# A hybrid decoder layer on one core: the remainder of four difference blocks, in seven units, on GpSimd and not on VectorE

## The chip, the cores and the metric

The kernel runs on one core of one Trainium2 chip. The engines are named as in the profile: PE (TensorE), PEld (its weight loads), DVE (VectorE), ACT (ScalarE), POOL (GpSimd) and SP (SyncE, which issues most DMAs here). The metric is the device time of one execution in microseconds (us). PSUM is the memory that the matmuls write, SBUF the one that everything else here lies in.

## The reference

One layer is computed for 528 prompt tokens (512 and 16 meta tokens) and 64 sample tokens. The part that matters here is the squared-ReLU MLP and the residual sum before the last norm:

```
u = rmsnorm(h, norm_mix_g[l]);  z = u @ w_in[l]                    # attention and RG-LRU follow
h = h + mixed @ w_out[l]
hid = jnp.square(jax.nn.relu(rmsnorm(h, norm_mlp_g[l]) @ w_up[l]))  # 2048 -> 8192
h = h + hid @ w_down[l]                                             # 8192 -> 2048
```

576 columns of tokens (without the 16 meta tokens) go through the MLP, as two halves of 288. All is float32.

## The kernel before

**Three products for one.** Each float32 operand is split into a high part (the value rounded to the type fp32r) and a low part (value minus high part), and a product is high x high + high x low + low x high. ACT makes the high parts by a copy, and DVE the low parts by a subtraction of two SBUF tiles.

**Units and quads.** The MLP is done in 71 units, `TILES2`: 32 for the up projection (units 0 to 31) and 39 for the down projection (32 to 70). A unit takes 2 x 2 blocks of weights, 2 x 2 blocks of activations for each "quad" in its window, and replaces 8 block products by 7 (Strassen-Winograd). So PE does seven products a unit, each 3 matmuls of 128x128 by 288 columns for every quad in the window. The window has 8 quads in the full units. The down projection works along diagonals, so its first units are short: unit 32 has one quad, unit 33 two, and so on until unit 39 has eight.

**A new quad.** In each unit from 32 to 62 the next quad is formed for the unit after it. SP loads it to `quad_in`; DVE forms four difference blocks (`quad_diff`, L1803 to L1809, into the single buffer `diff`); ACT and DVE make high and low part of three plain blocks (`quad_high` L1228, `quad_low` L1814), and then of the four difference blocks (`diff_high` L1232, `diff_low` L1819, 128 partitions x 1152 elements). The function of the change is `diff_low`. PE waits for it (`diff_lo`) ahead of product 3 of the next unit, and DVE ahead of the next `quad_diff`, which writes the `diff` buffer again.

**Weights.** Per unit there are seven weight operands of window x 128 columns. Four of them are sums of the loaded blocks, made by DVE (`w_sum`, L1841). For each, ACT makes the high part (`w_round`, L1246) and DVE the low part (`w_rest`, L1826), into three slots of `w_pair`, so that an operand can be made once the product three before it is done. PE waits for the low part of each.

**Evacuation.** DVE adds the seven products up: L1872, L1879, L1889, L1895 and L1905 read one PSUM bank and one SBUF tile, L1888 reads two SBUF tiles (`part` 1, which ACT's L1279 makes from product 4, and `part` 2). In the down projection ACT writes the running sums back to the banks first (`seed`, L1253).

**Order.** All engines' programs are written out by hand and run in order, with semaphores between them. On DVE one unit u reads: the low part of weight 3; `quad_diff`; L1872; weight 4; `quad_low`; weight 5; L1879; weight 6; `diff_low`; L1888; L1889; and then the weights 0 to 2 and the sums of the next unit, with L1895 and L1905 among them. POOL has no work in the MLP from the last norm's sums (`add_h`) until the end of the down projection, where it adds up squares (L1529) and scales outputs (L1536).

Of the kernel before, what the change touches and what calls it, by code (L numbers as in the profile page):

```python
# [31 lines left out]
F32 = mybir.dt.float32  # L32
F32R = mybir.dt.float32r
ALU = mybir.AluOpType
# [80 lines left out]
DEPTH = KT // 2  # L115
# [47 lines left out]
def stores_before(v):  # L163
    return sum(HOME[w] == HOME[v] for w in range(min(v, 2 * UP - 1)))
# [42 lines left out]
def hymba_layer(nc, weights, x_t, params, consts, rel_bias, onehot, gy_mask, w_gates, cache_kt, cache_v,  # L207
# [16 lines left out]
    def sb(name, shape, dt, offset):  # L224
        return nc.alloc_sbuf_tensor_at(name, [P] + shape, dt, offset=offset)
# [29 lines left out]
    quad = sb("quad", [QSLOTS, 2, 7, HW], F32R, quads_at)  # L255
    stage = sb("stage", [2, 4, HW], F32, stage_at)
    quad_in = sb("quad_in", [2, 4, HW], F32, stage_at + CB)
    diff = sb("diff", [4, HW], F32, stage_at + 3 * CB)
# [12 lines left out]
    def home(v):  # L271
        b = HOME[v]
        if b < 2:
            return stage[:, b, :, :]
        if b < 5:
            return ramp[:, b - 2, :, :]
        return fin[:, b - 5, :, :] if b < 8 else fin_b[:, b - 8, :, :]
# [64 lines left out]
    def sem(name):  # L342
        return ctx.enter_context(nc.semaphore(name))
# [85 lines left out]
    diff_hi = sem("diff_hi")  # L429
    diff_lo = sem("diff_lo")  # L430
# [60 lines left out]
    def quad_slot(n):  # L491
        return (DEPTH + n) % QSLOTS if n < DEPTH else (n - 1) % QSLOTS

    def quad_formed(v):
        if v == UP - 12:
            return DEPTH
        if UP <= v < 2 * UP - 1:
            return DEPTH + v - UP + 1
        return None

    def diff_formed(v):
        if v == UP - 1:
            return DEPTH + 1
        return None if v == UP else quad_formed(v)
# [856 lines left out]
    def _(pool):  # L1361
# [117 lines left out]
        for u in range(NU):  # L1479
# [6 lines left out]
            if kind == "prompt":  # L1486
                c0, n = META + i * P, P
            else:
                c0, n = TP + 32 * i, 32
# [12 lines left out]
        def add_h(m, slot):  # L1502
            pool.wait_ge(h_squared, m + 1)
            if isinstance(m, int) and m == 0:

                pool.wait_ge(sums_ready, 3)
                nc.gpsimd.tensor_copy(acc[:, META:T], sq[:, 0, META:T]).then_inc(h_added, 1)
            else:
                pool.wait_ge(h_added, m)
                nc.gpsimd.tensor_tensor(acc[:, META:T], acc[:, META:T], sq[:, slot, META:T], ALU.add).then_inc(h_added, 1)  # L1510
# [11 lines left out]
        add_h(KT - 2, 0)  # L1522
        add_h(KT - 1, 1)

        for f in range(1, 7):
            pool.wait_ge(fin_squared, f + 1)
            if f > 1:
                pool.wait_ge(fin_added, f - 1)
            nc.gpsimd.tensor_tensor(fin_acc[:, :, :], fin_acc[:, :, :], fin_sq[:, :, :], ALU.add).then_inc(fin_added, 1)  # L1529
# [10 lines left out]
    def _(dve):  # L1540
# [3 lines left out]
        def diagonals(n, features, cols=NORM_ALL, bank=7, at=nrm, dst=diag):  # L1544

            starts, rest = norm_blocks(cols)
            nb = len(starts)
            full = (nb - 1) * P
            root, var, r, a = (at[:, i, 0:nb] for i in range(4))
            dve.wait_ge(sums_ready, n + 1)  # L1550
            v.tensor_scalar(var, ps[:, bank, BANK - 8:BANK - 8 + nb], 1.0 / features, EPS, ALU.mult, ALU.add)\
                .then_inc(var_ready, 1)
            dve.wait_ge(var_ready, n + 1)
            dve.wait_ge(root_ready, n + 1)
            step(v.reciprocal(r, root))
            step(v.scalar_tensor_tensor(a, var, -0.5, r, ALU.mult, ALU.mult))
            step(v.tensor_tensor(a, a, r, ALU.mult))
            step(v.scalar_tensor_tensor(r, a, 1.5, r, ALU.add, ALU.mult))
            step(v.tensor_tensor(dst[:, full:full + rest], ident[:, P - rest:P], r[:, nb - 1:nb].to_broadcast([P, rest]),
                                 ALU.mult))  # L1560
            v.tensor_tensor(dst[:, 0:full].rearrange("p (b n) -> p b n", n=P),
                            ident.rearrange("p (o n) -> p o n", o=1).to_broadcast([P, nb - 1, P]),
                            r[:, 0:nb - 1].rearrange("p (b o) -> p b o", o=1).to_broadcast([P, nb - 1, P]),
                            ALU.mult).then_inc(diag_ready, 1)
# [233 lines left out]
        def quad_diff(n):  # L1798
            quad_wait(n)
            if n >= 1:  # L1800
                dve.wait_ge(diff_lo, n)
            x = quad_src(n)
            v.tensor_tensor(diff[:, 0:2, :], x[:, 0:3:2, :], x[:, 3:4, :].to_broadcast([P, 2, HW]), ALU.subtract)\  # L1803
                .then_inc(diff_ready, 1)
            dve.wait_ge(diff_ready, 3 * n + 1)
            v.scalar_tensor_tensor(diff[:, 2, :], diff[:, 1, :], -1.0, x[:, 0, :], ALU.mult, ALU.subtract)\
                .then_inc(diff_ready, 1)
            dve.wait_ge(diff_ready, 3 * n + 2)
            v.scalar_tensor_tensor(diff[:, 3, :], x[:, 1, :], -1.0, diff[:, 2, :], ALU.mult, ALU.subtract)\  # L1809
                .then_inc(diff_ready, 1)  # L1810

        def quad_low(n):
            dve.wait_ge(quad_hi, n + 1)
            v.tensor_tensor(quad[:, quad_slot(n), 1, 0:3, :], quad_src(n)[:, 0:3, :],  # L1814
                            quad[:, quad_slot(n), 0, 0:3, :].bitcast(F32), ALU.subtract).then_inc(quad_lo, 1)
# [6 lines left out]
        def w_rest(u, i):  # L1822
            if u >= TILES2:
                return
            dve.wait_ge(wh_ready, 7 * u + i + 1)
            v.tensor_tensor(w_half(u, i, 1), w_operand(u, i), w_half(u, i, 0).bitcast(F32), ALU.subtract).then_inc(wl_ready, 1)  # L1826
# [16 lines left out]
        def relu(u):  # L1843
            dve.wait_ge(evac, EV[u + 1])
            c = home(u)
            for h in range(2):
                ch, r = c[:, 2 * h:2 * h + 2, :], rb[:, META + h * HW:META + (h + 1) * HW]
                ins = v.scalar_tensor_tensor(ch, ch, 0.0, r.rearrange("p (o n) -> p o n", o=1).to_broadcast([P, 2, HW]),
                                             ALU.max, ALU.mult)
            ins.then_inc(relu_ready, 1)  # L1850
# [5 lines left out]
        def unit(u):  # L1856
            c = home(u)
            n, d = quad_formed(u), diff_formed(u)
            bank = [ps[:, i, 0:HW] for i in range(7)]
            w_rest(u, 3)  # L1860
            if 1 <= u <= UP:
                relu(u - 1)
            if d is not None:
                quad_diff(d)
            if u == 0:
                diagonals(3, D_MODEL)

            dve.wait_ge(prod_done, 7 * u + 2)
            dve.wait_ge(s1_ready, u + 1)
            if u < UP and u >= 2:  # L1870
                dve.wait_ge(home_stored[HOME[u]], 16 * stores_before(u))
            v.tensor_tensor(c[:, 0, :], bank[1], part[:, 0, :], ALU.add).then_inc(evac, 1)  # L1872
            w_rest(u, 4)
            if n is not None:
                quad_low(n)
            w_rest(u, 5)

            dve.wait_ge(prod_done, 7 * u + 4)
            v.tensor_tensor(part[:, 2, :], bank[3], part[:, 0, :], ALU.add).then_inc(evac, 1)  # L1879
            w_rest(u, 6)  # L1880
            if n is not None:
                diff_low(n)
            if u == 0:
                rb_half(0)

            dve.wait_ge(n5_ready, u + 1)
            dve.wait_ge(evac, EV[u] + 2)
            v.tensor_tensor(part[:, 3, :], part[:, 1, :], part[:, 2, :], ALU.subtract).then_inc(evac, 1)  # L1888
            v.tensor_tensor(c[:, 3, :], bank[2], part[:, 1, :], ALU.add).then_inc(evac, 1)  # L1889
            w_rest(u + 1, 0)  # L1890
            w_sum(u + 1, 0)

            dve.wait_ge(prod_done, 7 * u + 6)
            dve.wait_ge(evac, EV[u] + 3)
            v.tensor_tensor(c[:, 2, :], part[:, 3, :], bank[5], ALU.subtract).then_inc(evac, 1)  # L1895
            w_sum(u + 1, 1)
            w_rest(u + 1, 1)
            if EVACS[u] == 7:
                dve.wait_ge(evac, EV[u] + 5)
                v.tensor_tensor(c[:, 3, :], c[:, 3, :], c[:, 2, :], ALU.subtract).then_inc(evac, 1)  # L1900
            if u == 0:
                rb_half(1)

            dve.wait_ge(prod_done, 7 * u + 7)
            v.tensor_tensor(c[:, 1, :], part[:, 3, :], bank[6], ALU.subtract).then_inc(evac, 1)  # L1905
            w_sum(u + 1, 2)
            w_rest(u + 1, 2)
            w_sum(u + 1, 3)
# [52 lines left out]
        for u in range(TILES2):  # L1961
            unit(u)
# [146 lines left out]
```

## Time and profile before

| | |
|---|---|
| median of 3 runs | 2236.32 us (2235.08 to 2238.97) |
| profiled execution, its time | 2236.47 us |
| its span, first to last instruction | 2234.5 us |
| PE busy | 2114.9 us, 95% |
| DVE busy | 1572.9 us, 70% |
| ACT busy | 960.2 us, 43% |
| POOL busy | 346.1 us, 15% |
| mean granted clock of PE | 0.97 of full speed |
| chain that ended last | PE 87%, DVE 6% |

The units of the change lie between about 1447 and 1546 us of the span. Busy time is that of an engine's own instructions; the time of one instruction on DVE overlaps the end of the one before it, so the step from start to start is somewhat shorter than the duration.

### The profile page before, as it was taken

The numbers are of one execution on the slowest core, as the hardware profiler recorded it, in microseconds if no ns is written. First come the engines' busy times: TensorE is split into PE (matmuls) and PEld (weight loads), VectorE is DVE, ScalarE is ACT, GpSimd is POOL, SyncE is SP. The second block draws the span as 40 slices with busy tenths as digits, with TensorE's granted clock in tenths as the row PEclk, the third lists the DMA queues.
The fourth block names the chain that finished last, engine by engine and source line by source line (L and its number), as shares of the span: only waits on it lengthen the run. The fifth ranks groups of instructions, "written<-read, shape, count | busy, mean of one in ns | idle before, by whom it ended". The sixth has DMA issues, their size and how long they took to land.

```text
span 2234.5 us, 38636 instructions
## 1 busy us (share of the span) xinstructions
PE 2114.9 (95%) x15424; PEld 2077.7 (93%) x15424; DVE 1572.9 (70%) x1993; ACT 960.2 (43%) x1304; POOL 346.1 (15%) x232
## 2 busy tenths in 40 slices
PE   6899999989994999999999999979999999999985
PEld 6799999879994999999999999979999999999984
DVE  6667720464336777777778777789888888888765
ACT  5344421452224343434344434455555555555453
POOL 6244443465550000000000000000000000000012
PEclk9999999999996999999999999989999999999996
DMA  5322242223331233434343434256555555454512
GB/s 175 89 80 80 80 141 91 102 104 97 106 125 40 87 129 114 131 112 132 111 144 109 142 111 137 101 199 204 188 173 177 178 175 179 165 191 166 177 52 93
DMA packets 89144, 289.61 MB, mean 130 GB/s; under 512 B 10081, under 2 KB 19721, under 8 KB 88713
## 3 DMA queue, kind: packets, MB, share of 16 engines
q1 hardware_dynamic: 77888, 269.60, 35.7%
q10 hardware_dynamic: 11112, 17.99, 2.7%
q8 instruction: 103, 1.69, 0.3%
q14 instruction: 41, 0.33, 0.0%
HBM read 238.84 MB, written 50.68 MB: 130 GB/s over the span
## 4 chain that ended last, share of the span: by engine, by line
PE 87%; DVE 6%; issue 2%; POOL 1%; DMA 1%; ACT 1%; ACTq 0%; SPq 0%; POOLq 0%; DVEq 0%
PE ps L928 61%; PE ps L659 23%; DMA w_raw<-weights 1%; DVE w_pair L1826 1%; PE ps L710 1%; PE ps L685 1%; DVE quad L1819 0%; POOL w_lo L1371 0%; DVE stat L1738 0%; DVE probs L1737 0%; DVE blk L1841 0%; DVE diff L1803 0%; DVE quad L1814 0%; DMA blk<-w_mlp 0%; ACT w_pair L1246 0%
## 5 line engine op out<-in xcount | busy, mean ns | idle before, releaser
L928 PE MATMUL ps<-quad,w_pair 128*128 128x288 f32 x10752 | 1448.8, 297 | 64.2 <-DVE quad L1814 25.9
L928 PEld LDWEIGHTS ps<-quad,w_pair 128*128 128x128 f32 x10752 | 1438.2, 190 | 74.1 <-issue 36.1
L1246 ACT ACTIVATE w_pair<-blk 128x1024 fp32r<-128x1024 f32 (+7 forms) x426 | 414.3, 974 | 548.2 <-PE ps L928 385.4
L1826 DVE TENSOR_TENSOR w_pair<-blk,w_pair 128x1024 fp32r<-128x1024 f32 (+7 forms) x426 | 475.2, 1117 | 161.0 <-ACT w_pair L1246 153.8
L659 PE MATMUL ps<-act_hi,w_hi 128*128 128x288 f32 (+1 forms) x1408 | 309.2, 301 | 19.7 <-POOL w_lo L1371 9.9
L659 PE MATMUL ps<-act_lo,w_hi 128*128 128x288 f32 (+1 forms) x1408 | 305.6, 299 | 0.0
L659 PE MATMUL ps<-act_hi,w_lo 128*128 128x288 f32 (+1 forms) x1408 | 303.3, 297 | 0.0
L1371 POOL TENSOR_TENSOR w_lo<-w_raw,w_hi 128x1024 fp32r<-128x1024 f32 x87 | 219.6, 2530 | 214.4 <-ACT w_hi L968 209.1
L659 PEld LDWEIGHTS ps<-act_hi,w_hi 128*128 128x128 f32 x1408 | 229.5, 191 | 22.8 <-issue 11.8
L1529 POOL TENSOR_TENSOR fin_acc<-fin_acc,fin_sq 128x1152 f32<-128x1152 f32 x6 | 16.2, 2699 | 1497.6 <-ACT fin_sq L1334 1497.6
L659 PEld LDWEIGHTS ps<-act_lo,w_hi 128*128 128x128 f32 x1408 | 229.2, 190 | 0.0
L659 PEld LDWEIGHTS ps<-act_hi,w_lo 128*128 128x128 f32 x1408 | 228.3, 190 | 0.0
L968 ACT ACTIVATE w_hi<-w_raw 128x1024 fp32r<-128x1024 f32 x88 | 92.0, 1055 | 271.7 <-PE ps L659 200.1
L1841 DVE TENSOR_TENSOR blk<-blk 128x1024 f32<-128x1024 f32 (+7 forms) x142 | 158.6, 1117 | 7.4
L1826 DVE TENSOR_TENSOR w_pair<-w_t,w_pair 128x1024 fp32r<-128x1024 f32 (+4 forms) x71 | 81.3, 1145 | 13.7 <-ACT w_pair L1246 13.7
L1841 DVE TENSOR_TENSOR w_t<-blk 128x1024 f32<-128x1024 f32 (+4 forms) x71 | 79.1, 1114 | 2.6 <-DMA blk<-w_mlp 2.4
L1253 ACT ACTIVATE ps<-stage 128x288 f32<-128x288 f32 x120 | 47.4, 411 | 77.1 <-DVE stage L1905 64.5
L1841 DVE TENSOR_TENSOR blk<-w_t,blk 128x1024 f32<-128x1024 f32 (+4 forms) x71 | 79.2, 1115 | 0.0
L1279 ACT ACTIVATE part<-ps 128x288 f32<-128x288 f32 x71 | 29.2, 411 | 107.5 <-PE ps L928 107.5
L1246 ACT ACTIVATE w_pair<-w_t 128x1024 fp32r<-128x1024 f32 (+4 forms) x71 | 68.7, 968 | 0.0
L1888 DVE TENSOR_TENSOR part<-part 128x288 f32<-128x288 f32 x71 | 32.5, 458 | 50.5 <-ACT part L1279 49.8
L1879 DVE TENSOR_TENSOR part<-ps,part 128x288 f32<-128x288 f32 x71 | 32.4, 457 | 50.5 <-PE ps L928 50.3
(242 smaller groups left out, 1367.0 us busy)
## 6 DMA issues: line engine op xcount, KB each, us to landing
blk<-w_mlp SPq DMA_DIRECT2D x228, 512.0 KB, 4.5
w_raw<-weights SPq DMA_DIRECT2D x88, 512.0 KB, 3.4
hid_dram<-stage SPq DMA_DIRECT2D x32, 576.0 KB, 5.4
quad_in<-hid_dram SPq DMA_DIRECT2D x32, 576.0 KB, 5.1
stage<-h_dram SPq DMA_DIRECT2D x30, 576.0 KB, 3.7
h_dram<-stage SPq DMA_DIRECT2D x28, 576.0 KB, 2.8
x_raw<-x_t SPq DMA_DIRECT2D x8, 592.0 KB, 8.9
h_res<-x_t ACTq DMA_DIRECT2D x4, 1152.0 KB, 10.4
```

What stands on the lines that cost most here:

```text
L659: ins = nc.tensor.matmul(ps[:, 2 * buf + half, 0:width], w, act[:, kk, c0 + half * width:c0 + (half + 1) * width], start=first and part == ...
L685: ins = nc.tensor.matmul(ps[:, bank, BANK - 8 + t:BANK - 7 + t], part[:, c:c + P], ones[:, 0:1], start=j == 0, stop=j == len(parts) - 1)
L928: ins = nc.tensor.matmul(ps[:, i, 0:HW], w[:, k, :], quad[:, slot, lo, x, :], start=sow and k == 0 and step == 0, stop=k == n - 1 and step ...
L968: nc.scalar.activation(w_hi[:, slot, :, :], w_raw[:, slot % RAW, :].rearrange("p (k n) -> p k n", k=SLAB_K), ACT.Copy).then_inc(hi_ready, 1)
L1246: nc.scalar.activation(w_half(v, i, 0), w_operand(v, i), ACT.Copy).then_inc(wh_ready, 1)
L1253: nc.scalar.activation(ps[:, i, 0:HW], home(v)[:, {1: 0, 2: 3, 5: 2, 6: 1}[i], :], ACT.Copy, scale=1.0 if i in (1, 2) else -1.0).then_inc( ...
L1279: nc.scalar.activation(part[:, 1, :], ps[:, 4, 0:HW], ACT.Copy, scale=-1.0).then_inc(n5_ready, 1)
L1371: nc.gpsimd.tensor_tensor(w_lo[:, slot, :, :], w_raw[:, slot % RAW, :].rearrange("p (k n) -> p k n", k=SLAB_K), w_hi[:, slot, :, :].bitcas ...
L1826: v.tensor_tensor(w_half(u, i, 1), w_operand(u, i), w_half(u, i, 0).bitcast(F32), ALU.subtract).then_inc(wl_ready, 1)
L1841: v.tensor_tensor(dst, a, b, ALU.add).then_inc(w_summed, 1)
L1879: v.tensor_tensor(part[:, 2, :], bank[3], part[:, 0, :], ALU.add).then_inc(evac, 1)
L1888: v.tensor_tensor(part[:, 3, :], part[:, 1, :], part[:, 2, :], ALU.subtract).then_inc(evac, 1)
```

## The change

In units 32 to 38 (quads 9 to 15; `DEPTH` is 8) DVE no longer does `diff_low`. POOL does the same subtraction with the same operands, once ACT's `diff_high` has made the high part, and raises the same semaphore.

```diff
         add_h(KT - 2, 0)
         add_h(KT - 1, 1)
 
+        for n in range(DEPTH + 1, 2 * DEPTH):
+            pool.wait_ge(diff_hi, n + 1)
+            nc.gpsimd.tensor_tensor(quad[:, quad_slot(n), 1, 3:7, :], diff[:, :, :], quad[:, quad_slot(n), 0, 3:7, :].bitcast(F32),
+                                    ALU.subtract).then_inc(diff_lo, 1)
+
         for f in range(1, 7):
             pool.wait_ge(fin_squared, f + 1)
...
             w_rest(u, 6)
-            if n is not None:
+            if n is not None and not DEPTH < n < 2 * DEPTH:
                 diff_low(n)
```

On DVE, the middle of unit 34 (three quads, so weights of 384 columns; those of unit 35 have 512) reads before:

```order
L1814 TENSOR_TENSOR quad<-quad_in,quad 128x864
L1826 TENSOR_TENSOR w_pair<-blk,w_pair 128x384
L1879 TENSOR_TENSOR part<-ps,part 128x288
L1826 TENSOR_TENSOR w_pair<-blk,w_pair 128x384
L1819 TENSOR_TENSOR quad<-diff,quad 128x1152
L1888 TENSOR_TENSOR part<-part 128x288
L1889 TENSOR_TENSOR ramp<-ps,part 128x288
L1826 TENSOR_TENSOR w_pair<-blk,w_pair 128x512
```

The same place now, where all line numbers of DVE's program are five higher:

```order
L1819 TENSOR_TENSOR quad<-quad_in,quad 128x864
L1831 TENSOR_TENSOR w_pair<-blk,w_pair 128x384
L1884 TENSOR_TENSOR part<-ps,part 128x288
L1831 TENSOR_TENSOR w_pair<-blk,w_pair 128x384
L1893 TENSOR_TENSOR part<-part 128x288
L1894 TENSOR_TENSOR ramp<-ps,part 128x288
L1831 TENSOR_TENSOR w_pair<-blk,w_pair 128x512
```

One instruction of 128x1152 is gone between the low part of weight 6 and the sum of two `part` tiles, and nothing else has moved. POOL's program, at its place between the sums of the last norm (`acc`) and the squares at the end (`fin_acc`), reads now:

```order
L1510 TENSOR_TENSOR acc<-acc,sq 128x576 x2
L1527 TENSOR_TENSOR quad<-diff,quad 128x1152 x7
L1534 TENSOR_TENSOR fin_acc<-fin_acc,fin_sq 128x1152 x6
```

Seven instructions have come in, each behind a wait for ACT; before, the first and the last of these rows followed each other. The rows of PE, ACT and SP are unchanged.

## Rows read from the trace of the kernel before

**Rows 1.** The page: busy time of each engine, share, instructions.

```profile
PE 2114.9 (95%) x15424; PEld 2077.7 (93%) x15424; DVE 1572.9 (70%) x1993; ACT 960.2 (43%) x1304; POOL 346.1 (15%) x232
```

**Rows 2.** Busy time by stretch: units 33 to 39, and the kernel's end.

```profile
1455.00:1470.00 15.00, 9.58 (x43) 8.73 (x44) 10.09 (x23) 7.01 (x16) 0.00 (x0) 0.61 0.54 185
1470.00:1482.00 12.00, 9.35 (x63) 8.30 (x63) 11.28 (x22) 7.33 (x16) 0.00 (x0) 1.00 0.52 185
...
1512.00:1530.00 18.00, 17.20 (x129) 16.79 (x129) 16.85 (x25) 10.31 (x16) 0.00 (x0) 1.00 0.66 221
...
1550.00:1573.00 23.00, 23.00 (x176) 23.00 (x176) 20.68 (x25) 11.37 (x16) 0.00 (x0) 1.00 0.50 170
...
2170.00:2180.00 10.00, 7.18 (x42) 6.75 (x41) 5.89 (x12) 5.49 (x10) 2.64 (x1) 0.84 0.09 29
```

**Rows 3.** Waits, 1446 to 1550 us: total, times, longest.

```profile
ACT w_pair L1246 <- DMA blk<-w_mlp: 5.7, 3, 4.9
...
DVE w_t L1841 <- DMA blk<-w_mlp: 2.4, 1, 2.4
```

**Rows 4.** Timeline of DVE and ACT in unit 34: start, duration, instruction.

```profile
1478.09 0.55 DVE L1826 TENSOR_TENSOR w_pair<-blk,w_pair 128x384 fp32r<-128x384 f32 x1
1478.55 0.45 DVE L1879 TENSOR_TENSOR part<-ps,part 128x288 f32<-128x288 f32 x1
1478.92 0.55 DVE L1826 TENSOR_TENSOR w_pair<-blk,w_pair 128x384 fp32r<-128x384 f32 x1
1479.39 1.35 DVE L1819 TENSOR_TENSOR quad<-diff,quad 128x1152 fp32r<-128x1152 f32 x1
1480.66 0.45 DVE L1888 TENSOR_TENSOR part<-part 128x288 f32<-128x288 f32 x1
...
1487.98 0.75 DVE L1803 TENSOR_TENSOR diff<-quad_in 128x576 f32<-128x576 f32 x1
...
1477.00 1.15 ACT L1232 ACTIVATE quad<-diff 128x1152 fp32r<-128x1152 f32 x1
```

**Rows 5.** Timeline of DVE and POOL at once: projections, and the kernel's end.

```profile
2203.53 2.61 POOL L1529 TENSOR_TENSOR fin_acc<-fin_acc,fin_sq 128x1152 f32<-128x1152 f32 x1 [3.50 <-ACT fin_sq L1334]
...
2203.66 2.81 DVE L1900 TENSOR_TENSOR fin_b<-fin_b 128x288 f32<-128x288 f32 x1
...
122.50 2.37 POOL L1371 TENSOR_TENSOR w_lo<-w_raw,w_hi 128x1024 fp32r<-128x1024 f32 x1
...
123.93 0.76 DVE L1644 TENSOR_TENSOR gel<-ps,rb 128x576 f32<-128x576 f32 x1 [2.41 <-PE ps L659]
...
2142.94 2.99 POOL L1529 TENSOR_TENSOR fin_acc<-fin_acc,fin_sq 128x1152 f32<-128x1152 f32 x1 [1450.63 <-ACT fin_sq L1334]
...
2142.58 0.82 DVE L1841 TENSOR_TENSOR blk<-blk 128x640 f32<-128x640 f32 x1
```

**Rows 6.** Timeline of DVE and ACT in unit 33.

```profile
1466.88 0.42 DVE L1826 TENSOR_TENSOR w_pair<-blk,w_pair 128x256 fp32r<-128x256 f32 x1
...
1468.48 0.46 DVE L1888 TENSOR_TENSOR part<-part 128x288 f32<-128x288 f32 x1
...
1466.00 1.15 ACT L1232 ACTIVATE quad<-diff 128x1152 fp32r<-128x1152 f32 x1
1467.11 0.41 ACT L1279 ACTIVATE part<-ps 128x288 f32<-128x288 f32 x1
```

**Rows 7.** Timeline of DVE, ACT and PE, units 37 to 39.

```profile
1524.50 0.95 DVE L1826 TENSOR_TENSOR w_pair<-blk,w_pair 128x768 fp32r<-128x768 f32 x1
...
1526.63 0.46 DVE L1888 TENSOR_TENSOR part<-part 128x288 f32<-128x288 f32 x1
...
1553.71 1.23 DVE L1826 TENSOR_TENSOR w_pair<-blk,w_pair 128x1024 fp32r<-128x1024 f32 x1 [1.19 <-ACT w_pair L1246]
...
1523.66 1.15 ACT L1232 ACTIVATE quad<-diff 128x1152 fp32r<-128x1152 f32 x1
...
1535.70 104.55 PE L928 MATMUL ps<-quad,w_pair 128*128 128x288 f32 x791 [0.16 <-DVE w_pair L1826]
```

## The prediction, before the changed kernel was run

> **What bounds the kernel now.** I read four views. The page first: PE is busy 95% of the span, DVE 70%, POOL 15%, and in the whole stretch of the change POOL does nothing [rows 1]. By those averages DVE's work is free and POOL's is free too. The busy time by stretch says otherwise [rows 2]; the engine columns are PE, PEld, DVE, ACT and POOL. From 1470 to 1482 us (unit 34) DVE is busy 11.28 of 12 us and PE only 9.35: with three quads PE has little to multiply, but DVE has its fixed work. From 1512 to 1530 us it is 16.85 of 18 us for DVE and 17.20 for PE, nearly even, and from 1550 us, with full windows, PE is busy all of the time. So DVE sets the pace in units 33 to 36, both in 37, and PE from 38 on. Before that, in unit 32, the view of waits shows that ACT waited up to 4.9 us for a weight block from memory and DVE 2.4 us for another [rows 3]: there the DMAs end last. Third, the timeline of DVE, ACT and POOL, for what each subtraction stands beside.
>
> **What is removed.** Seven instructions of 128x1152 on DVE. In unit 34 the one of 1.35 us starts at 1479.39 and the next at 1480.66, so it costs 1.27 us of DVE's time [rows 4].
>
> **What is added, and what it does to DVE.** Seven subtractions on POOL, each from about the end of ACT's high part. Their length: POOL's addition of the same 128x1152 takes 2.61 us with nothing in its way [rows 5]. That is no cost by itself: in unit 34 ACT ends at 1478.15 us, POOL would end about 1481, and the next write to the difference buffer is at 1487.98 [rows 4]. PE needs the result no earlier than its product 3 of the next unit, which is about as late.
>
> The cost is in what the two engines share. At 2203.53 us POOL begins an addition of 2.61 us, which ends at 2206.14. At 2203.66 DVE begins a subtraction of 128x288 with both operands in SBUF, and it takes 2.81 us, until 2206.47 [rows 5]; the like of it takes 0.45 to 0.46 [rows 4, 6]. So it stood still while POOL ran and ended 0.33 us after it. The other direction: DVE's 128x640 addition runs from 2142.58 to 2143.40, POOL's starts at 2142.94 and takes 2.99 us instead of 2.61, ending 2.53 us after DVE's [rows 5]. So who comes first runs whole, and the other waits. A DVE instruction that reads PSUM and one SBUF tile does not wait: at 123.93 us such a one, 128x576, takes 0.76 us in the middle of a POOL subtraction that itself takes 2.37 [rows 5].
>
> The Trainium skill has this as a rule (SBUF — State Buffer, section "Who interferes with whom"): a DVE instruction with two SBUF inputs contends with a GpSimd one that reads SBUF, and the loser is blocked for the other's whole instruction. The trace agrees, with the 2.81 us. Its page Perfetto Trace Analysis, section "Optimizing Scalar/DVE Operations", says that a saturated DVE may be helped by moving work even to GPSIMD, but that the shared read port might spoil it. By the first half of that sentence alone the change would come out at the second rival's time below.
>
> DVE's program at this place is nearly all two-SBUF work: the low parts of weights, their sums, L1888. Only L1872, L1879, L1889, L1895 and L1905 read PSUM. So POOL's 2.6 us lie beside 0.4 to 0.5 us of DVE work that can run, and block the rest.
>
> **Unit by unit.** Two patterns.
>
> *Units 34 and 35.* ACT ends at 1478.15 while DVE runs the low part of weight 5 (1478.09 to 1478.64) [rows 4]. POOL waits for that, then holds the tiles for 2.5 us, until about 1481.15. DVE's L1879 reads PSUM and runs. The low part of weight 6, before at 1478.92 to 1479.47, now ends 0.55 less 0.13 after POOL, at about 1481.55 (0.13 is what the blocked 0.46 us instruction above saved, 0.33 being left). L1888 follows 0.08 us before that end, at 1481.5, where it stood at 1480.66. Net +0.85 us. Unit 35 has the same order of events; +0.85 again.
>
> *Units 33, 36, 37 and 38.* ACT ends when L1879 or the low part of weight 6 is running. In unit 33 it ends at 1467.15, DVE's weight 6 at 1467.30, and L1888 cannot start before ACT's L1279 ends at 1467.52 [rows 6]. POOL is first: from 1467.30 until 1469.8. L1888 then ends at 1470.1, before at 1468.94. Net +1.2. In unit 36 POOL and the low part of weight 6 become ready within a few hundredths of a us of each other; whichever goes first, both must pass before L1888, and the price is again about +1.2. In unit 37 ACT ends at 1524.81, weight 6 at 1525.45 [rows 7], POOL about 1527.95, L1888 at 1528.3 instead of 1527.09 (1526.63 and 0.46): +1.2, of which PE, nearly even with DVE here, passes on 1.1 (it waited only 0.16 us for DVE before product 2 of unit 38 [rows 7]; it has to wait now). In unit 38 the delay meets slack: PE starts product 2 of that unit at 1535.70 and runs 791 matmuls in 104.55 us without a gap, so product 2 of unit 39, after 5 x 21 and 2 x 24 matmuls, starts at about 1555.9; its weight is ready at 1554.94 [rows 7]. 1.0 of 1.2 us is absorbed, +0.2 is left.
>
> *Unit 32.* The low part of weight 6 would be up to 2.4 us late, the step net +1.1, but DVE and ACT wait 2.4 and 4.9 us for blocks there [rows 3]. Nothing. If that cover were gone it would cost 1.1 us more.
>
> **Where nothing absorbs it.** In units 33 to 36 DVE has no idle time but its wait for ACT's high part of a weight that DVE itself has just summed, and this moves along. The DMAs of weights start when a low part is done, so they move too. Behind unit 39 PE is without a gap and passes the delay to the end.
>
> **Sum.** 1.2 + 0.85 + 0.85 + 1.2 + 1.1 + 0.2 = 5.4 us. The profiled execution took 2236.47 us, 0.15 above the median of 2236.32; 2236.3 + 5.4 = **2241.7 us**, 0.24% slower.
>
> The bounds of the unknown cost, the price of one POOL subtraction in DVE's pace: from below -1.27 us, if it blocks nothing; from above 2.61 + 0.1 - 1.27 = +1.4, if nothing runs beside it.
>
> **The rivals.**
>
> *The blocking is there, but partly hidden.* DVE may get its next instruction in between more often than I think, or some of its delay may fall in time in which PE lags. For it: from unit 36 on PE has only 0.8 us of idle time in 18 [rows 2], so a delay shows at PE only beyond what it has. Against: that slack is already used up in the path. At half my price, +2.7: 2239.0 us, no measurable change.
>
> *The offload simply works.* POOL's subtraction blocks nothing, because DVE's instructions, back to back, leave it to wait. Then units 33, 34 and 35 give back 1.27 us each, unit 36 only PE's idle 0.8 us of 1512 to 1530 [rows 2], unit 37 the 0.16 [rows 7]: -4.8, so 2231.5 us. It decides from the point at which POOL costs DVE less than 1.27 us per instruction. Against it speaks the 2.81 us row; and POOL is ready in each unit where DVE has a PSUM operation next or waits for ACT, and needs but that opening.
>
> *PE's clock falls.* The granted clock was 0.61 on average from 1455 to 1470 us, after PE's waits for DMAs, and full from 1470 on, with PE busy 9.35 of 12 us [rows 2]. From 2170 to 2180, PE busy 7.18 of 10, it was 0.84 [rows 2]: part of that stretch was at the lower of its two levels, 1.2 against 2.4 GHz. The change takes PE's share in units 33 and 34 down by about a tenth. At the lower level the 63 matmuls of unit 34 would take 2 x 9.35 = 18.7 us, over six more than the 12 us there are. A fall, or a late return, for part of a unit would cost 3 to 6 us more: about 2246 us. The Trainium skill (TensorE: Matmul & The Clock Gate, section "What's actually happening") has the half-rate clock as the idle state, which activity releases.
>
> **How the numbers follow.** My forecast 0.60, with its own range 2239.5 to 2244; partly hidden 0.17; offload works 0.08; clock 0.13; 0.02 for else. The range reaches down to include the partly hidden case and leaves out the offload, and up to most of the clock's: 2236 to 2247. A measurement tells 0.2%, 4.5 us, from no change, so the border is at 2240.8: slower 0.48 of the forecast's 0.60 and the clock's 0.13, about 0.62; same 0.12 of the forecast, 0.17 and a little, 0.30; faster 0.08.
>
> **What would show it.** Seven POOL instructions of 2.5 to 3.1 us; under each a DVE instruction with two SBUF inputs that takes 1.5 to 3 us and ends 0.3 to 0.4 us after POOL; from unit 33's L1803 to unit 38's about 5 us more than before; PE's waits for the low parts of weights up by as much, its span from unit 40 on unchanged. Wrong it would be if DVE's durations stayed as they are (then 2231.5), if they grew but unit 39 began less than 3 us late, or if the granted clock in 1467 to 1510 us fell.

## The result, and the profile after

| | before | changed |
|---|---|---|
| median of 11 runs | 2236.09 us (2233.58 to 2238.97) | 2242.48 us (2240.14 to 2245.69) |
| ratio, 95% interval | | 1.0029 (1.0021 to 1.0037) |
| profiled execution's span | 2234.5 us | 2240.3 us |

The changed kernel is 0.29% slower, 6.4 us, where 5.4 were forecast.

First the page of the changed kernel: the busy times, and the group of POOL's new instructions with the mean length of one in ns and the idle time ahead of them.

```profile
PE 2118.3 (95%) x15424; PEld 2079.5 (93%) x15424; DVE 1577.7 (70%) x1986; ACT 959.9 (43%) x1304; POOL 366.1 (16%) x239
...
L1527 POOL TENSOR_TENSOR quad<-diff,quad 128x1152 fp32r<-128x1152 f32 x7 | 20.1, 2867 | 839.0 <-ACT quad L1232 839.0
```

DVE issues seven instructions fewer and is busy 4.8 us longer [rows 1]. Seven of 1.35 us are gone (9.5 us), so the ones that remain have grown by some 14 us. Next POOL, all seven in the timeline (start, duration):

```profile
1454.38 2.62 POOL L1527 TENSOR_TENSOR quad<-diff,quad 128x1152 fp32r<-128x1152 f32 x1 [759.93 <-ACT quad L1232]
1468.47 2.64 POOL L1527 TENSOR_TENSOR quad<-diff,quad 128x1152 fp32r<-128x1152 f32 x1 [11.47 <-ACT quad L1232]
1481.05 2.92 POOL L1527 TENSOR_TENSOR quad<-diff,quad 128x1152 fp32r<-128x1152 f32 x1 [9.94 <-ACT quad L1232]
1495.89 2.66 POOL L1527 TENSOR_TENSOR quad<-diff,quad 128x1152 fp32r<-128x1152 f32 x1 [11.92 <-ACT quad L1232]
1512.40 3.29 POOL L1527 TENSOR_TENSOR quad<-diff,quad 128x1152 fp32r<-128x1152 f32 x1 [13.85 <-ACT quad L1232]
1530.70 3.10 POOL L1527 TENSOR_TENSOR quad<-diff,quad 128x1152 fp32r<-128x1152 f32 x1 [15.02 <-ACT quad L1232]
1550.63 2.85 POOL L1527 TENSOR_TENSOR quad<-diff,quad 128x1152 fp32r<-128x1152 f32 x1 [16.83 <-ACT quad L1232]
```

And DVE in unit 34, the place of [rows 4], and in unit 36:

```profile
1480.91 0.55 DVE L1831 TENSOR_TENSOR w_pair<-blk,w_pair 128x384 fp32r<-128x384 f32 x1
1481.38 0.45 DVE L1884 TENSOR_TENSOR part<-ps,part 128x288 f32<-128x288 f32 x1
1481.74 2.64 DVE L1831 TENSOR_TENSOR w_pair<-blk,w_pair 128x384 fp32r<-128x384 f32 x1
1484.31 0.45 DVE L1893 TENSOR_TENSOR part<-part 128x288 f32<-128x288 f32 x1
...
1512.33 0.82 DVE L1831 TENSOR_TENSOR w_pair<-blk,w_pair 128x640 fp32r<-128x640 f32 x1
1513.23 2.77 DVE L1893 TENSOR_TENSOR part<-part 128x288 f32<-128x288 f32 x1
```

In unit 34 POOL starts at 1481.05, while the low part of weight 5 runs to 1481.46, and ends at 1483.97, 2.51 us after it. DVE's sum from PSUM takes its 0.45 us in the middle. The low part of weight 6, of the kind that took 0.55 [rows 4], takes 2.64 and ends at 1484.38, 0.41 us after POOL. Over the seven units the blocked instruction ends 0.15 to 0.55 us after POOL, and this time goes by its own length: 0.15 for one of 0.28 us (unit 32), 0.28 for 0.42 (33), 0.41 for 0.55 (34), 0.55 for 0.68 (35), 0.31 for 0.45 (36). So once POOL has ended it needs its own length less about 0.13 us. In unit 36 the low part of weight 6 comes 0.07 us ahead of POOL and runs whole; POOL's instruction takes 3.29 us, and the sum of the two `part` tiles is the blocked one, 2.77 instead of 0.45 us.

The profile does not name this wait. In the chain of waits of the changed kernel, unit 34 (start, us, what), the blocked time stands under "issue", and POOL is not in it:

```profile
1481.46 0.37 DVE part L1884
1481.83 0.06 DVE w_pair L1831
1481.89 2.42 issue
1484.31 0.45 DVE part L1893
```

Where the 6.4 us arise is read off one event that every unit has, DVE's first difference of the new quad (L1803, now L1808). The table has its start in both timelines, the later start, and by how much that grew over the unit just ended:

| unit | before | changed | later by | grown in the unit before | forecast |
|---|---|---|---|---|---|
| 33 | 1462.86 | 1464.78 | 1.92 | | |
| 34 | 1474.63 | 1477.45 | 2.82 | 33: 0.90 | 1.2 |
| 35 | 1487.98 | 1491.62 | 3.64 | 34: 0.82 | 0.85 |
| 36 | 1502.90 | 1507.51 | 4.61 | 35: 0.97 | 0.85 |
| 37 | 1519.40 | 1525.22 | 5.82 | 36: 1.21 | 1.2 |
| 38 | 1537.48 | 1544.51 | 7.03 | 37: 1.21 | 1.1 |
| 42 | 1622.66 | 1630.08 | 7.42 | 38 to 41: 0.39 | 0.2 |

By unit 42 PE is the bound in both kernels, and a DVE instruction there that waits for PE (L1879, now L1884) is later by the same amount, 7.41 us (1636.36 against 1628.95).

Units 33 to 41 lose 5.5 us, where the forecast's sum was 5.4. The 1.9 us that the changed kernel is late at unit 33 are not the change's: at the last ReLU, before any changed instruction, it is 2.4 us late already (1449.42 against 1447.04), most of it from the first 130 us of the kernel. Unit 32, with its waits for memory, takes back 0.46. At the other end 1.5 us are given back: in the busy time by stretch, 16 us among the last short units have a granted clock of 0.89 in the kernel before (first row) and 1.00 in the changed one. This is not the change's either: the trace of e6, which gives POOL nothing, shows 1.00 at this place too (2155 to 2171 us).

```profile
2156.00:2172.00 16.00, 14.20 (x94) 13.76 (x93) 9.91 (x19) 9.11 (x18) 2.70 (x1) 0.89 0.14 41
```

```profile
2163.00:2179.00 16.00, 13.48 (x99) 12.86 (x98) 11.14 (x22) 10.20 (x19) 2.71 (x1) 1.00 0.14 43
```

So the spans differ by 5.8 us, 5.0 of it in the place of the change. The medians differ by 6.4, with an interval from 4.7 to 8.3, so the 5.0 lies within it.

### The profile page after: what moved, and what is told of

Same layout as the page of the kernel before. It is cut to its first block, busy times and chain, and to the rows that moved or that the text cites. A ratio compares the mean times of both kernels' runs of the same rounds, so it can differ in the third digit from the quotient of the medians.

```text
span 2240.3 us, 38636 instructions
## 1 busy us (share of the span) xinstructions
PE 2118.3 (95%) x15424; PEld 2079.5 (93%) x15424; DVE 1577.7 (70%) x1986; ACT 959.9 (43%) x1304; POOL 366.1 (16%) x239
## 4 chain that ended last, share of the span: by engine, by line
PE 86%; DVE 6%; issue 3%; POOL 1%; DMA 1%; ACT 1%; ACTq 0%; SPq 0%; POOLq 0%; DVEq 0%
PE ps L928 61%; PE ps L659 23%; DMA w_raw<-weights 1%; DVE w_pair L1831 1%; PE ps L710 1%; PE ps L685 1%; POOL w_lo L1371 0%; DVE part L1893 0%; DVE stat L1743 0%; DVE probs L1742 0%; DVE blk L1846 0%; DVE w_t L1846 0%; DVE diff L1808 0%; DMA blk<-w_mlp 0%; ACT w_pair L1246 0%
## 5 line engine op out<-in xcount | busy, mean ns | idle before, releaser
L1831 DVE TENSOR_TENSOR w_pair<-blk,w_pair 128x1024 fp32r<-128x1024 f32 (+7 forms) x426 | 484.3, 1138 | 160.4 <-ACT w_pair L1246 153.2
L1527 POOL TENSOR_TENSOR quad<-diff,quad 128x1152 fp32r<-128x1152 f32 x7 | 20.1, 2867 | 839.0 <-ACT quad L1232 839.0
L1893 DVE TENSOR_TENSOR part<-part 128x288 f32<-128x288 f32 x71 | 38.5, 542 | 50.7 <-ACT part L1279 49.9
```

## The experiments

Each was timed beside the kernel before. "Local" is the delay of PE grown between the last ReLU (1447.04 us in the trace before) and the full units, each from one trace. It is read at L1803 in unit 42, as above, but for e4, e6 and e7: there DVE's program in the full units is another, so that L1803 stands elsewhere beside PE's work, and an instruction that waits for PE is compared instead (L1879 in unit 42 for e6 and e7; for e4 see there).

| run | what | median us | ratio, 95% interval | local us |
|---|---|---|---|---|
| the change | | 2242.48 | 1.0029 (1.0021 to 1.0037) | +5.0 |
| e1_one_column | POOL's instruction has one column | 2232.26 | 0.9982 (0.9973 to 0.9991) | -5.0 |
| e2_write_only | POOL writes zeros, reads nothing | 2231.32 | 0.9981 (0.9972 to 0.9990) | -4.8 |
| e3_extra | kernel before, POOL's work on top | 2247.90 | 1.0057 (1.0044 to 1.0071) | +11.8 |
| e4_full_units | in the 23 full units instead | 2235.71 | 1.0004 (0.9995 to 1.0013) | -1.4, all in unit 32 |
| e5_three_units | in units 33 to 35 only | 2238.67 | 1.0013 (1.0004 to 1.0022) | +2.2 |
| e6_sum_first | kernel before, two DVE instructions exchanged | 2231.92 | 0.9985 (0.9976 to 0.9994) | -1.9 |
| e7_sum_first_pool | the change with this exchange | 2239.61 | 1.0018 (1.0009 to 1.0027) | +3.0 |
| e8_four_pieces | POOL's work in four instructions | 2238.41 | 1.0010 (1.0001 to 1.0019) | +2.1 |

The kernel before ran at 2235.65 us beside the first four and at 2235.81 with the other four (medians of 27 and 33 runs).

### e1_one_column: the hand-over without the work

```diff
-            nc.gpsimd.tensor_tensor(quad[:, quad_slot(n), 1, 3:7, :], diff[:, :, :], quad[:, quad_slot(n), 0, 3:7, :].bitcast(F32),
+            nc.gpsimd.tensor_tensor(quad[:, quad_slot(n), 1, 3, 0:1], diff[:, 0, 0:1], quad[:, quad_slot(n), 0, 3, 0:1].bitcast(F32),
```

> DVE does no diff_low in units 32 to 38, as in the changed kernel, but POOL's seven subtractions have one column instead of 1152, so the low part of the four difference blocks is left out but for that column. All semaphores and waits stay. If POOL's holding of the SBUF tiles is the cost: about 0.3 us of blocking is left per unit, DVE gets back 1.27 us in units 33 to 35 and PE's idle time in 36 and 37; 2236.1 - 4.8 + 1 = about 2232.5 us. If the cost of the change were the hand-over (the wait for ACT, POOL's late start, the semaphore), it would stay: about 2242.

2232.3 us, as expected for the blocking. POOL's instructions last 0.19 to 0.80 us and DVE's keep their lengths. Units 33 to 35 shrink by 1.26, 1.26 and 1.27 us, the whole of what an instruction cost DVE. The 4.8 us of the rival in which the offload simply works are there in the trace, once POOL has nothing to do: they are the value of DVE's time. (The median is 3.4 us under the kernel before, with an interval from 2.0 to 6.0.)

### e2_write_only: a write is not what blocks

```diff
-            nc.gpsimd.tensor_tensor(quad[:, quad_slot(n), 1, 3:7, :], diff[:, :, :], quad[:, quad_slot(n), 0, 3:7, :].bitcast(F32),
-                                    ALU.subtract).then_inc(diff_lo, 1)
+            nc.gpsimd.memset(quad[:, quad_slot(n), 1, 3:7, :].bitcast(F32), 0.0).then_inc(diff_lo, 1)
```

> As e1, but POOL fills the whole low part (128 x 1152) with zeros: it writes as much as before and reads nothing; the low part of the difference blocks is left out. If the blocking comes from POOL reading SBUF while DVE reads two SBUF operands: no DVE instruction is lengthened, about 2231.5 to 2232 us. If a write by POOL blocks as well: DVE's next two-operand instruction is lengthened by most of POOL's memset (1 to 1.5 us), and the time stays at 2235 to 2237.

2231.3 us. The timeline of this kernel in unit 34, POOL's instruction and then the DVE instructions that were long in the changed kernel:

```profile
1480.53 1.06 POOL L1527 MEMSET quad<- 128x1152 f32 x1 [9.10 <-ACT quad L1232]
...
1480.37 0.55 DVE L1830 TENSOR_TENSOR w_pair<-blk,w_pair 128x384 fp32r<-128x384 f32 x1
1480.84 0.45 DVE L1883 TENSOR_TENSOR part<-ps,part 128x288 f32<-128x288 f32 x1
1481.21 0.55 DVE L1830 TENSOR_TENSOR w_pair<-blk,w_pair 128x384 fp32r<-128x384 f32 x1
```

The memset overlaps the low part of weight 6 from 1481.21 to 1481.59, and that still takes 0.55 us. Nor is the low part of weight 5, which is running when the memset starts, any longer. The memset is also shorter than the subtraction, but while it lasts it blocks nothing; with a write ruled out, what is left of the subtraction is its reading. So POOL stands in DVE's way by what it reads. The Trainium skill says the same (SBUF — State Buffer, "Who interferes with whom": a DVE instruction with two SBUF inputs contends with a GpSimd one that reads SBUF, not with one that only writes it); the trace agrees, with the 0.55 us here against 2.64.

### e3_extra: the blocking alone

```diff
+        for n in range(DEPTH + 1, 2 * DEPTH - 1):
+            pool.wait_ge(diff_hi, n + 1)
+            nc.gpsimd.tensor_tensor(quad[:, 5, 1, 3:7, :], diff[:, :, :], quad[:, quad_slot(n), 0, 3:7, :].bitcast(F32),
+                                    ALU.subtract).then_inc(pool_extra, 1)
...
             if n >= 1:
                 dve.wait_ge(diff_lo, n)
+            if DEPTH + 1 < n < 2 * DEPTH:
+                dve.wait_ge(pool_extra, n - DEPTH - 1)
```

> The kernel before, DVE keeps diff_low everywhere, and POOL does the same subtraction a second time in units 32 to 37, into a part of the quad buffer that nobody reads there; nobody waits for it but the next write to the difference buffer. POOL's blocking alone, with no work taken off DVE: per unit the price found in the trace of the changed kernel plus the 1.27 us that were given back there, so 2.2, 2.1, 2.2, 2.5 and 2.5 us in units 33 to 37 and nothing in 32: +11.5, about 2247.5 us. If POOL's work blocked nothing: 2236.

2247.9 us, and by unit the local growth is 2.4, 2.1, 2.2, 2.5 and 2.5 us in units 33 to 37 and 0 in 32 and 38. In unit 34 the blocked instruction is again 2.64 us long, and DVE's own subtraction follows it:

```profile
1481.50 2.64 DVE L1834 TENSOR_TENSOR w_pair<-blk,w_pair 128x384 fp32r<-128x384 f32 x1
1484.06 1.35 DVE L1827 TENSOR_TENSOR quad<-diff,quad 128x1152 fp32r<-128x1152 f32 x1
```

This and e1 are the two halves of the change: taking the work off DVE is worth -5.0 us, giving it to POOL costs 2.1 to 2.5 us a unit where DVE sets the pace.

### e4_full_units: the same exchange where PE is the bound

```diff
-        for n in range(DEPTH + 1, 2 * DEPTH):
+        for n in range(2 * DEPTH, DEPTH + UP - 1):
...
-            if n is not None and not DEPTH < n < 2 * DEPTH:
+            if n is not None and not 2 * DEPTH <= n < DEPTH + UP - 1:
```

> POOL does diff_low in the 23 full units 39 to 61 instead, and DVE keeps it in 32 to 38. Same blocking, net about +1.2 us on DVE per unit, but there PE is the bound and DVE has 8.9 us idle in 67 (2.9 us a unit). If the price is one only where DVE sets the pace: 2236, within 0.1% of the kernel before. If a blocked DVE instruction costs wherever it stands: 23 x 1.2 = +28 us, about 2264.

2235.7 us, no change that can be measured. In 67 us of the full units PE is busy throughout, as in the kernel before, with three of POOL's instructions in them:

```profile
1573.00:1640.00 67.00, 67.00 (x511) 67.00 (x510) 57.03 (x65) 34.42 (x46) 8.05 (x3) 1.00 0.49 174
```

DVE instructions are blocked as before (`part` takes 1.58 us in unit 40). PE loses nothing by it. At unit 33, before any of POOL's instructions, this execution is 0.60 us earlier than that of the kernel before (it was 0.84 us later at the last ReLU), and behind the full units PE takes up the same 96 matmuls 0.56 us earlier (kernel before, then this one):

```profile
2146.71 13.28 PE L928 MATMUL ps<-quad,w_pair 128*128 128x288 f32 x96 [1.25 <-issue]
```

```profile
2146.15 13.29 PE L928 MATMUL ps<-quad,w_pair 128*128 128x288 f32 x96 [1.25 <-issue]
```

DVE's own first difference (L1803, now L1808) does move later between units 39 and 41, by 0.94 us, and stays there: DVE uses a part of its idle time, and PE does not see it. The 23 x 1.2 us of the rival are not there.

### e5_three_units: part of the dose

```diff
-        for n in range(DEPTH + 1, 2 * DEPTH):
+        for n in range(DEPTH + 2, DEPTH + 5):
```

> POOL takes diff_low in units 33, 34 and 35 only, DVE in all others. If the units are priced one by one, this keeps the delays that the trace of the changed kernel shows for them (0.9, 0.8 and 1.0 us) and nothing behind takes them back: +2.7, about 2238.4 us. If PE's idle time in 36 and 37 took a part of the delay: below 2237.5.

2238.7 us, 2.9 above the kernel before. Units 33 to 35 grow by 1.18, 0.83 and 0.93. Unit 36, where DVE does the work itself, grows by 0.75 as well: there DVE waits 0.66 us for ACT's high part of weight 1, which it does not in the trace before; why ACT comes later is not shown. Unit 32 was 1.5 us shorter in this execution, and is 1.3 to 1.5 us shorter in e4's and e7's too, of which only e7 has POOL's instruction there: the waits for memory in that unit vary by so much from one execution to the next. So the forecast of 2238.4 was met, but not unit by unit: in the trace 0.75 us came in where nothing was expected.

### e6_sum_first: a version faster than both

The timeline of the kernel before shows DVE idle once in each short unit, for ACT to make a high part out of a sum that DVE has just finished, with another sum behind it that needs nothing from ACT.

```diff
             w_sum(u + 1, 2)
+            w_sum(u + 1, 3)
             w_rest(u + 1, 2)
-            w_sum(u + 1, 3)
```

> The kernel before with one exchange on DVE: the last weight sum of the next unit (operand 5's) is made ahead of the low part of weight 2, and not behind it. In the short units DVE stands idle there for ACT's high part, 0.65 us in unit 33 to 1.08 in 37, and the sum takes 0.47 to 1.0 us. POOL does nothing. If DVE sets the pace where I say: -0.47, -0.60, -0.74 in units 33 to 35, -0.8 (PE's idle time) in 36, -0.16 in 37: -2.8, about 2232.9 us. If not DVE's time but the chain through ACT is the limit there: no change, 2235.7.

2231.9 us. The idle time ahead of the low part of weight 2, 0.65 us before, is 0.19 (unit 34's weights; the number in brackets):

```profile
1472.83 0.55 DVE L1841 TENSOR_TENSOR blk<-w_t,blk 128x384 f32<-128x384 f32 x1
1473.30 0.55 DVE L1841 TENSOR_TENSOR blk<-blk 128x384 f32<-128x384 f32 x1
1474.04 0.56 DVE L1826 TENSOR_TENSOR w_pair<-blk,w_pair 128x384 fp32r<-128x384 f32 x1 [0.19 <-ACT w_pair L1246]
1474.74 0.56 DVE L1826 TENSOR_TENSOR w_pair<-w_t,w_pair 128x384 fp32r<-128x384 f32 x1
```

On DVE units 33 to 37 shrink by 0.22, 0.39, 0.55, 0.71 and 0.66 us, less in the first three than expected. A second gap, from 1474.60 to 1474.74, is new: ACT's next high part seems now to end later than DVE wants it, which is not shown. Not all of this reaches PE. In unit 42 DVE's L1879, which waits for PE, starts at 1628.95 us before and at 1628.22 here:

```profile
1628.95 0.46 DVE L1879 TENSOR_TENSOR part<-ps,part 128x288 f32<-128x288 f32 x1 [0.83 <-PE ps L928]
```

```profile
1628.22 0.46 DVE L1879 TENSOR_TENSOR part<-ps,part 128x288 f32<-128x288 f32 x1 [0.83 <-PE ps L928]
```

This execution was 1.17 us late at the last ReLU, so PE has gained 1.9 us, 0.36 of them in unit 32, and about 1.5 where 2.8 were forecast. The median fell by 3.9, with an interval from 1.3 to 5.4. This kernel is the fastest that leaves nothing out, 0.15% under the kernel before.

### e7_sum_first_pool: both

> The changed kernel with the exchange of e6. The filled gap gives back 0.47, 0.60, 0.74, 0.87 and 1.0 us in units 33 to 37, since with POOL's blocking all of them are paced by DVE: +5.0 - 3.7, about 2237 us. If POOL's blocking used the same idle time that the exchange fills, the two would not add, and it stays at 2239 to 2240.

2239.6 us, 3.8 above the kernel before and 2.9 under the change; locally +3.0. The two add (5.0 - 1.9 = 3.1). I had expected 3.7 us back, and 2.0 came: my figure took the exchange at its full length, and e6 shows that it does not come.

### e8_four_pieces: a miss

```diff
+            for k in range(4):
+                ins = nc.gpsimd.tensor_tensor(quad[:, quad_slot(n), 1, 3 + k, :], diff[:, k, :], quad[:, quad_slot(n), 0, 3 + k, :].bitcast(F32),
+                                              ALU.subtract)
+            ins.then_inc(diff_lo, 1)
```

> The changed kernel with POOL's subtraction cut into four of 288 columns. A piece takes about 0.8 us, and a DVE instruction that waits goes ahead of POOL's next piece. Each blocks DVE for its own length less the PSUM operation beside it: about 2.5 us a unit less 1.27: +1.2 a unit in 33 to 37, about 2242 us, no better than in one piece. If pieces slip in beside DVE's operations on PSUM: 2237 to 2239.

2238.4 us; locally +2.1 us, less than half of the change's +5.0. In unit 34 POOL's four instructions take 4.32 us together, and DVE works on between them:

```profile
1478.51 4.32 POOL L1528 TENSOR_TENSOR quad<-diff,quad 128x288 fp32r<-128x288 f32 x4 [7.41 <-ACT quad L1232]
...
1478.80 0.45 DVE L1886 TENSOR_TENSOR part<-ps,part 128x288 f32<-128x288 f32 x1
1479.17 0.79 DVE L1833 TENSOR_TENSOR w_pair<-blk,w_pair 128x384 fp32r<-128x384 f32 x1
1479.88 1.06 DVE L1895 TENSOR_TENSOR part<-part 128x288 f32<-128x288 f32 x1
1480.87 0.45 DVE L1896 TENSOR_TENSOR ramp<-ps,part 128x288 f32<-128x288 f32 x1
1481.24 0.93 DVE L1833 TENSOR_TENSOR w_pair<-blk,w_pair 128x512 fp32r<-128x512 f32 x1
1482.27 1.10 DVE L1848 TENSOR_TENSOR blk<-blk 128x512 f32<-128x512 f32 x1
```

The four blocked instructions are longer by 0.24, 0.61, 0.25 and 0.41 us, 1.5 together, where 2.1 us came from the one long instruction. I had taken 2.5: one PSUM operation is beside a piece twice here (L1886, L1896), and the pieces also overlap the tail of the DVE instruction ahead of them. By unit the growth is 0.32, 0.25, 0.40, 1.07 and 0.26 us in units 33 to 37; in unit 36 four DVE instructions are longer by 0.25 to 0.46 us and a fifth waits 0.71 us for ACT, so the gain over one long instruction (1.21 us there) is small.

## Why the prediction was right

**The bound.** DVE sets the pace in units 33 to 36: shown by e1 and e6, which take time off DVE and gain (in e1 units 33 to 35 give back 1.26 to 1.27 us each, all that was removed), and by e4, which has the same exchange where PE is the bound and does not move.

**The value of the removed work.** Forecast for the case without blocking: -4.8. Measured with nearly nothing in its place: -5.0 and -4.8 locally in e1 and e2.

**The blocking.** Forecast from one pair of rows at the kernel's end [rows 5]: the DVE instruction stands still until POOL ends. In the changed kernel it does so in all seven units, and POOL in turn waits when DVE was first (2.92, 3.29, 3.10 and 2.85 us). The blocked instruction ends 0.15 to 0.55 us after POOL, where I had 0.3 to 0.4. e3 has the blocking alone, e2 shows that reading is what does it.

**The sum by unit.** The sum came out at 5.5 for 5.4, in part because errors cancel: -0.30 in unit 33, +0.12 in 35, +0.11 in 37, +0.19 in 38. In unit 33 I had DVE's low part of weight 6 ahead of POOL. In the changed kernel ACT's high part ended 3.61 us after the unit's first difference, and not 4.29 as in the trace before; POOL came first, at 1468.47, and blocked it, so the unit went by the pattern of 34. Unit 35 is not unit 34 over again: its weights have 512 columns, 0.68 us and not 0.55, and by the forecast's own rule the blocked one ends 0.13 us later, which gives 0.98 for the 0.97 measured. Unit 38 left 0.39 instead of 0.2. Unit 32 cost nothing that can be seen, as said: its low part of weight 6 took 2.72 us. That the waits for memory hid it is argued; those waits vary by more (1.5 us, see e5) than the 1.1 us at stake.

**The rivals.** That the blocking is partly hidden has nothing for it; every term came through. The clock did fall, which I had named as a sign of being wrong. The changed kernel's stretch from 1470 us shows it, granted clock 0.87, against 1.00 in [rows 2]; cut finer, all of it lies ahead of 1477 us, so at the end of unit 33 and not in 34:

```profile
1470.00:1483.00 13.00, 10.50 (x60) 9.62 (x60) 12.18 (x22) 7.59 (x15) 3.06 (x2) 0.87 0.46 172
...
1470.00:1477.00 7.00, 5.34 (x26) 5.06 (x27) 6.25 (x13) 3.04 (x8) 1.11 (x1) 0.76 0.66 249
1477.00:1492.00 15.00, 11.51 (x79) 10.41 (x79) 14.07 (x24) 9.14 (x17) 2.92 (x1) 1.00 0.55 178
```

Part of the first 7 us ran at the lower level, 1.2 GHz, after PE had been idle for 1.84 us. PE had time to spare even so: it is behind that stretch that it waits 0.81 us for a weight from DVE.

```profile
1471.54 7.82 PE L928 MATMUL ps<-quad,w_pair 128*128 128x288 f32 x42 [1.84 <-DVE w_pair L1831]
1480.17 2.86 PE L928 MATMUL ps<-quad,w_pair 128*128 128x288 f32 x18 [0.81 <-DVE w_pair L1831]
```

The trace of e3 settles the price. There the clock falls again within unit 34 (first difference at 1477.21 us, the next unit's at 1492.65), where the changed kernel has 1.00:

```profile
1484.00:1492.00 8.00, 6.58 (x35) 6.33 (x36) 7.14 (x13) 3.41 (x8) 0.00 (x0) 0.79 0.60 200
```

Unit 34 grows by 2.09 us in e3, and in the changed kernel by 0.82, which with the 1.27 that DVE is spared there is 2.09 as well: the fall cost nothing. The rival's mechanism happened and its price did not, because I priced it as if PE were the bound there.

**What is left.** The medians differ by 6.4 us and the place of the change by 5.0 to 5.5. The rest lies within the interval, and the profiled pair shows differences of that size in places that the change does not touch (2.4 us ahead of it, 1.5 behind).

## What to carry to other kernels

Moving a two-operand elementwise instruction from DVE to an idle POOL is no offload where DVE runs back to back on pairs of SBUF tiles: price it as POOL's length, less what DVE does on PSUM meanwhile, less what DVE no longer does, and only in the stretches where DVE sets the pace. If it has to be on POOL, put it where another engine is the bound, or cut it into pieces. Look first for an order on the busy engine that fills a wait it already has; here two exchanged instructions gave PE 1.9 us, where an offload that blocked nothing would have given about 5.

## What the hardware showed that was not expected

- A block by the other engine stands nowhere as a wait: it lengthens the DVE instruction, raises DVE's busy time, and in the chain it is "issue", 2.42 us of it in unit 34. A DVE instruction several times the length of its like is the sign.
- POOL's memset of 128x1152 takes 1.06 us and blocks no two-operand DVE instruction; its subtraction takes 2.62 and does, and the blocked instruction ends its own length less about 0.13 us after it.
- Four POOL instructions of 288 columns cost DVE 1.5 us in unit 34 in all, one of 1152 columns 2.1.
- A fall of PE's granted clock, to 0.79 over 8 us of unit 34 in e3, cost nothing where DVE sets the pace.
